# Two more LRU channel groups in the first mixer slot, the first norm in halves, and a bfloat16 copy of the down weights made in memory

## The edit

Start: the first four tiles are scaled and shifted by halves of 512 columns (`dve_first`). Slot 0: groups 2 and 3 of the LRU path are moved here from slots 2 and 3, with buffers of their own (`xc2`, `xc3`, `gl2`, `gl3`), and so is the scaling of tile 5; tile 1 gets a rotary table of its own, loaded early. Background: the parts of `dve_bg` that release bank 5 become `dve_bg_out`; it runs after the mask and before the gate product in slots 0 to 4, and before the mask from slot 5 on. Down weights: in slots 3 to 13 a DMA copies 256 rows of `w_dn` from DRAM to DRAM, float32 to bfloat16; the loads at the end of the mixer read that copy.

```diff
+    at(st, "xc2", [128, 512])
...
+    at(st + 8192 + 2048, "tab1", [128, 2, 8, 64])
...
 def sp_program(e, G, B, S, F):
...
+    e.wait_ge(S["h0"], 1)
+    e.dma_start(out=B["tab1"][:], in_=G["c_rope"][cols(1)]).then_inc(S["d_tab1"], 16)
...
 def pe_slot(e, B, S, F, tau):
...
-    if T != 1:
+    if T == 0 or T >= 4:
         pe_L1(e, B, S, F, T)
     pe_x(e, B, S, F, tau + 4)
     pe_qkT(e, B, S, F, T)
     if T == 0:
         pe_qk(e, B, S, F, 1)
-        pe_L1(e, B, S, F, 1)
+        for i in (1, 2, 3):
+            pe_L1(e, B, S, F, i)
...
 def act_slot(e, B, S, F, tau, c):
...
     if T == 0:
-        act_L1(e, B, S, F, 1)
+        act_square(e, B, S, F, 5, B["h"][:])
+        for i in (1, 2, 3):
+            act_L1(e, B, S, F, i)
...
+def dve_first(e, B, S, F, T, half, c):
+
+    k, bank = cols(half, 512), "23"[half]
+    x = xbuf(B, T)
+    e.wait_ge(S["free" + bank], F.up(bank, "gs", half))
+    e.wait_ge(S["rr"], T + 1)
+    i = e.scalar_tensor_tensor(x[:, k], x[:, k], B["rstd"][:, T:T + 1], B["gs_row"][:, k], ALU.mult, ALU.mult)
...
+    e.tensor_tensor(B["he%d" % T][:, k], x[:, k], B["sh_row"][:, k], ALU.add).then_inc(S["h0"], 1)
...
 def dve_slot(e, B, S, F, tau, c):
...
-    dve_scale(e, B, S, F, tau + 4)
     if T != 1:
+        dve_scale(e, B, S, F, tau + 4)
         dve_rope(e, B, S, F, T)
...
-    if T != 1:
+    if T == 0 or T >= 4:
         dve_conv(e, B, S, F, T, c)
     if T == 0:
         dve_rope(e, B, S, F, 1)
         dve_conv(e, B, S, F, 1, c)
+        dve_scale(e, B, S, F, 5)
+        dve_conv(e, B, S, F, 2, c)
+        dve_conv(e, B, S, F, 3, c)
     if tau >= 1:
         dve_fin(e, B, S, F, tau - 1, c)
-    if tau in BG_EARLY:
-        dve_bg(e, B, S, F, tau, c)
+    if tau >= 5:
+        dve_bg_out(e, B, S, F, tau)
...
+    if tau < 5:
+        dve_bg_out(e, B, S, F, tau)
     sg = B["sg%d" % (T % 2)]
...
 def pool_slot(e, G, B, S, F, tau, c):
...
+    if 3 <= tau <= 13:
+        pool_cast(e, G, S, tau - 3)
...
 def wdn_rows(G, a, b):
 
-    return G["w_dn"].rearrange("(m p) n -> p m n", p=128)[:, a:b, :]
+    return G["dn_scr"].rearrange("(m p) n -> p m n", p=128)[:, a:b, :]
+
+
+def pool_cast(e, G, S, q):
+
+    e.dma_start(out=G["dn_scr"][cols(q, 256), :], in_=G["w_dn"][cols(q, 256), :]).then_inc(S["d_cast"], 16)
...
 def pool_ffn(e, G, B, S, F, c):
...
+    e.wait_ge(S["d_cast"], 16 * 11)
     e.dma_start(out=B["wdn_hi"][:, 0:7, :], in_=wdn_rows(G, 8, 15)).then_inc(S["d_dn0"], 16)
```

More of the change, by code:

```diff
@@ L98 @@
     + ["dve", "act", "pool"]
-    + ["d_ident", "d_vfm", "d_c", "d_xs", "d_mask", "d_rot", "d_sst", "d_tab", "d_xt", "d_xe0", "d_xe1", "d_xe2", "d_xe3",
+    + ["d_ident", "d_vfm", "d_c", "d_xs", "d_mask", "d_rot", "d_sst", "d_tab", "d_tab1", "d_cast", "d_xt", "d_xe0", "d_xe1", "d_xe2", "d_xe3",
        "d_w0", "d_w1", "d_w2", "d_w3", "d_wri", "d_wout"] + ["d_win%d" % j for j in range(6)]
@@ L150, in declare @@
     dout("o_cfsT", [128, NFF, 2, NS])
+    d["dn_scr"] = nc.dram_tensor("dn_scr", [DFF, D], BF16, kind="Internal").ap()
     d["x1_scr"] = nc.dram_tensor("x1_scr", [SEQ, D], F32, kind="Internal").ap()
@@ L279, in allocate @@
         at(st + 4096 * i, "xr%d" % i, [128, D])
+    at(st, "xc2", [128, 512])
+    at(st + 2048, "xc3", [128, 512])
+    at(st + 4096, "gl2", [128, 512])
+    at(st + 8192 + 6144, "gl3", [128, 512])
+    at(st + 8192 + 2048, "tab1", [128, 2, 8, 64])
     at(st, "wc4", [128, 4, 8, 128], BF16)
@@ L323, in xbuf, with lbuf @@
     return B["xe%d" % T] if T < 4 else B["xt"]
+def lbuf(i):
+    return i if i < 4 else i % 2
 def xsem(S, T):
@@ L411, in sp_slot @@
         sp_load_S(e, G, B, S, tau - 11)
-    if tau + 1 < NT:
-        e.wait_ge(S["rot"], tau + 1)
+    if 1 <= tau and tau + 1 < NT:
+        e.wait_ge(S["rot"], 1 if tau == 1 else tau + 1)
         e.dma_start(out=B["tab"][:], in_=G["c_rope"][cols(tau + 1)]).then_inc(S["d_tab"], 16)
@@ L568, in pe_x @@
     if T < 4:
-        e.wait_ge(S["h0"], T + 1)
+        e.wait_ge(S["h0"], T + 5)
     else:
@@ L997, in act_L1 @@
     k = i % 4
-    if i >= 2:
+    if i >= 4:
         e.wait_ge(S["cat"], i - 1)
@@ L1002, in act_L1 @@
     o = VFM["clw"][0] + k * 4 + 3
-    e.activation(B["xc%d" % (i % 2)][:], B["ps2"][:, :], AF.Identity, scale=B["vfm"][:, o:o + 1],
+    e.activation(B["xc%d" % lbuf(i)][:], B["ps2"][:, :], AF.Identity, scale=B["vfm"][:, o:o + 1],
                  bias=V(B, "clb")[:, k:k + 1]).then_inc(S["xci"], 1)
     e.wait_ge(S["full3"], F.up("3", "L1", i))
-    e.activation(B["gl%d" % (i % 2)][:], B["ps3"][:, :], AF.Gelu_apprx_tanh).then_inc(S["free3"], 1)
+    e.activation(B["gl%d" % lbuf(i)][:], B["ps3"][:, :], AF.Gelu_apprx_tanh).then_inc(S["free3"], 1)
 def act_gn(e, B, S, F, T):
@@ L1048, in act_slot @@
     e.activation(B["sg%d" % (T % 2)][:], B["ps1"][:, :], AF.Tanh, scale=0.5).then_inc(S["tg"], 1)
-    if tau + 5 < NT + 4:
+    if 1 <= tau and tau + 5 < NT + 4:
         act_square(e, B, S, F, tau + 5, B["h"][:])
@@ L1199, in dve_program @@
                                    ALU.mult).then_inc(S["gsmh"], 1)
[L1200 to L1204, removed]
+    for half in range(2):
+        for T in range(4):
+            dve_first(e, B, S, F, T, half, c)
     for tau in range(NT):
@@ L1221, in dve_ada @@
                     over(V(B, "b_ada")[:, 4 * hb:4 * hb + 4], 17), ALU.add).then_inc(S["free5"], 1)
+def dve_first(e, B, S, F, T, half, c):
[4 more added lines that the diff above has]
+    i = e.scalar_tensor_tensor(x[:, k], x[:, k], B["rstd"][:, T:T + 1], B["gs_row"][:, k], ALU.mult, ALU.mult)
+    if half == 1:
+        i.then_inc(S["hs"], 1)
+        e.wait_ge(S["hs"], T + 1)
+    else:
+        e.wait_ge(S["dve"], c(i))
+    e.tensor_tensor(B["he%d" % T][:, k], x[:, k], B["sh_row"][:, k], ALU.add).then_inc(S["h0"], 1)
 def dve_scale(e, B, S, F, T):
-    if T == 0:
-        e.wait_ge(S["free3"], F.up("3", "gs", 1))
     if T == NT:
@@ L1236, in dve_fin @@
     s, k = divmod(i, 4)
-    u, ig, xc = B["u"], B["ig"], B["xc%d" % (i % 2)]
+    u, ig, xc = B["u"], B["ig"], B["xc%d" % lbuf(i)]
     e.wait_ge(S["sqr"], i + 1)
@@ L1254, in dve_rope @@
     e.wait_ge(S["full01"], F.up("01", "qk", T))
-    e.wait_ge(S["d_tab"], 16 * (T + 1))
+    if T == 1:
+        e.wait_ge(S["d_tab1"], 16)
+    else:
+        e.wait_ge(S["d_tab"], 16 * max(T, 1))
     if T >= 1:
@@ L1260, in dve_rope @@
     m2 = B["m2"][:, :].rearrange("p (h t d) -> p h t d", h=8, t=2)
-    cos, sin = B["tab"][:, 0], B["tab"][:, 1]
+    tab = B["tab1" if T == 1 else "tab"]
+    cos, sin = tab[:, 0], tab[:, 1]
     e.tensor_tensor(m1, v, cos.unsqueeze(2).broadcast_to([128, 8, 2, 64]), ALU.mult)
@@ L1309, in dve_conv @@
     s, k = divmod(i, 4)
-    xc = B["xc%d" % (i % 2)]
+    xc = B["xc%d" % lbuf(i)]
     e.wait_ge(S["xci"], i + 1)
@@ L1355, in dve_ret @@
     e.tensor_tensor(B["ret%d" % (t % 2)][:], B["gn"][:], B["sg%d" % (t % 2)][:], ALU.mult).then_inc(S["ret"], 1)
-BG_EARLY = (5, 6, 7, 10)
 def dve_slot(e, B, S, F, tau, c):
@@ L1389, in dve_slot @@
     e.scalar_tensor_tensor(sg[:], sg[:], 1.0, B["ps1"][:, :], ALU.add, ALU.mult).then_inc(S["free1"], 1)
-    if tau not in BG_EARLY:
-        dve_bg(e, B, S, F, tau, c)
+    dve_bg(e, B, S, F, tau, c)
     if 11 <= tau <= 14:
@@ L1395, in dve_slot, with dve_bg_out @@
         dve_x1(e, B, S, F, tau - 5, 0)
-def dve_bg(e, B, S, F, tau, c):
+def dve_bg_out(e, B, S, F, tau):
     if tau in ADA_SLOT:
         dve_ada(e, B, S, F, ADA_SLOT[tau])
-    if tau == 6:
-        e.wait_ge(S["free5"], F.up("5", "ada", 9))
-        e.scalar_tensor_tensor(B["gsf"][:], B["modT"][:, 4, :, 16], 1.0, V(B, "g_ffn"), ALU.add, ALU.mult).then_inc(S["gsf"], 1)
     if tau == 1:
@@ L1406, in dve_bg @@
         e.tensor_scalar(B["s_ms"][:], B["ps5"][:, 0:NS], 1.0 / D, EPS, ALU.mult, ALU.add).then_inc(S["free5"], 1)
-    if tau == 2:
-        e.wait_ge(S["s_rs"], 1)
-        dve_s_norm(e, B, S, "xsT", 0, "g_mix", c).then_inc(S["s_h"], 1)
     if tau == 7:
@@ L1412, in dve_bg @@
         e.tensor_copy(B["s_xl"][:].rearrange("p a b -> p (a b)"), B["ps5"][:, 0:4 * NS]).then_inc(S["s_xl"], 1)
[L1413 to L1416, removed]
     if tau == 10:
@@ L1423, in dve_bg @@
         e.tensor_copy(B["s_qT"][:].rearrange("p h b -> p (h b)"), B["ps5"][:, 0:4 * NS]).then_inc(S["free5"], 1)
+def dve_bg(e, B, S, F, tau, c):
+    if tau == 6:
+        e.wait_ge(S["free5"], F.up("5", "ada", 9))
+        e.scalar_tensor_tensor(B["gsf"][:], B["modT"][:, 4, :, 16], 1.0, V(B, "g_ffn"), ALU.add, ALU.mult).then_inc(S["gsf"], 1)
+    if tau == 2:
+        e.wait_ge(S["s_rs"], 1)
+        dve_s_norm(e, B, S, "xsT", 0, "g_mix", c).then_inc(S["s_h"], 1)
+    if tau == 8:
+        dve_s_rope(e, B, S, F, c)
+    if tau == 9:
+        dve_s_conv(e, B, S, c)
+    if tau == 10:
         pr = B["s_proj"]
@@ L1784, in pool_cat @@
         e.wait_ge(S["full" + done], F.up(done, "O", 4 * (s - 2) + 3))
-    e.tensor_tensor(B["catl%d" % (s % 2)][:, k, :], B["xc%d" % (i % 2)][:], B["gl%d" % (i % 2)][:], ALU.mult).then_inc(S["cat"], 1)
```

(3 more changed lines are left out.)

## What the kernel has to compute

```python
h = rmsnorm(x, g_mix) * (1.0 + scale_m) + shift_m        # scale, shift, gates from silu(c) @ w_ada
q, k, v, g_ret, x_lru, g_lru = jnp.split(h @ w_in, offs, axis=-1)
o, s_ret = retention(rotary(q), rotary(k) * 128 ** -0.5, v, s_ret)      # 4 heads, chunks of 128
ret_out = silu(g_ret) * normalise(o)
xc, _ = causal_dwconv(x_lru, s_conv_lru, conv_lru_w, conv_lru_b)        # width 4
hl, _ = rg_lru(xc, s_h, pos, w_r, b_r, w_i, b_i, lam)                   # gated scan
x = x + gate_m * (concat([ret_out, hl * gelu(g_lru)]) @ w_out)
h = rmsnorm(x, g_ffn) * (1.0 + scale_f) + shift_f
uc, _ = causal_dwconv(h @ w_up_conv, s_conv_ffn, conv_ffn_w, conv_ffn_b)   # width 3
x = x + gate_f * ((gelu(uc) * (h @ w_up_gate)) @ w_down)                # w_down 2816 x 1024
y = rmsnorm(x, g_final)
```

## Baseline

| | before |
|---|---|
| time, median of 3 | 991.27 us (991.04 to 992.43) |
| profiled execution | 992.78 us |
| its span, slowest core (4) | 990.9 us (the cores: 975.6 to 990.9) |
| TensorE busy | 874.5 us (88%) |
| VectorE busy | 566.9 us (57%) |
| ScalarE, GpSimd busy | 428.4 us (43%), 284.5 us (29%) |
| DMA | 108.94 MB, mean 110 GB/s |

### One profiled run, no edit

One profiled execution on the slowest core, in us unless ns is written; L12 is line 12 of the kernel. 1 busy time (PEld: TensorE's weight loads), 2 busy tenths in 40 slices (PEclk: granted clock), 3 DMA queues, 4 the chain that ended last, 5 costly groups with the idle time before them and its releaser, 6 DMA issues.

```text
span 990.9 us, 16200 instructions; the slowest of 8 cores (975.6 to 990.9 us)
## 1 busy us (share of the span) xinstructions
PE 874.5 (88%) x5244; PEld 427.3 (43%) x5244; DVE 566.9 (57%) x1001; ACT 428.4 (43%) x719; POOL 284.5 (29%) x400
## 2 busy tenths in 40 slices
PE   0466978799898899999999889999999999999996
PEld 0433444345444444544445554444444444444442
DVE  0164575677989587776454532566426663366643
ACT  3125665677767474564133312343324433233310
POOL 4121543455456453453114022011231102300000
PEclk9988877799999998888888879999999999999999
DMA  8999843435554455699999953310152002330002
GB/s 209 172 184 178 178 89 85 86 86 128 112 118 99 136 164 146 172 177 149 188 244 181 167 106 75 76 43 0 26 135 77 22 1 65 85 106 23 1 23 85
DMA packets 51906, 108.94 MB, mean 110 GB/s; under 512 B 10336, under 2 KB 20208, under 8 KB 50544
## 3 DMA queue, kind: packets, MB, share of 16 engines
q0 software_dynamic: 19920, 53.22, 33.6%
q1 hardware_dynamic: 31904, 54.68, 17.4%
HBM read 124.60 MB, written 21.82 MB: 148 GB/s over the span
## 4 chain that ended last, share of the span: by engine, by line
PE 72%; DVE 13%; issue 6%; DMA 5%; ACT 2%; DVEq 1%; POOL 1%; SPq 0%; POOLq 0%; ACTq 0%
PE ps L851 16%; PE ps L823 14%; PE ps L819 13%; PE ps L584 10%; PE ps L700 6%; DMA sb_wada<-w_ada 3%; PE ps L596 2%; PE ps L776 2%; DMA sb_tab<-c_rope 1%; PE ps L562 1%; DVE sb_ac L1535 1%; DVE sb_m L1262 1%; ACT sb_ac L1112 1%; PE ps L737 1%; PE ps L576 1%
## 5 line engine op out<-in xcount | busy, mean ns | idle before, releaser
L823 PE MATMUL ps<-sb_hT,sb_wg 128*128 128x512 bf16 x704 | 171.9, 388 | 4.4 <-DVE sb_aT L1545 3.0
L819 PE MATMUL ps<-sb_hT,sb_wc 128*128 128x512 bf16 x704 | 172.4, 390 | 0.0
L1535 DVE SCALAR_TENSOR_TENSOR sb_ac<-ps,sb_vfm,sb_ac 128x511 f32<-128x511 f32 (+1 forms) x176 | 131.9, 749 | 56.1 <-ACT sb_ac L1112 39.5
L584 PE MATMUL ps<-sb_win,sb_hT 128*128 128x512 bf16 x512 | 133.2, 419 | 3.7 <-DVE sb_m L1264 2.7
L823 PEld LDWEIGHTS ps<-sb_hT,sb_wg 128*128 128x128 bf16 x704 | 65.7, 99 | 103.7 <-issue 49.9
L1111 ACT ACTIVATE sb_ucar<-ps 128x2 f32<-128x2 f32 x88 | 15.2, 172 | 214.3 <-PE ps L819 214.3
L819 PEld LDWEIGHTS ps<-sb_hT,sb_wc 128*128 128x128 bf16 x704 | 70.0, 100 | 85.7 <-issue 18.1
L851 PE MATMUL ps<-sb_wdn_hi,sb_aT 128*128 128x512 bf16 x448 | 103.0, 382 | 0.0
L1734 POOL TENSOR_TENSOR sb_h<-sb_xt,sb_sh_row 128x1024 bf16<-128x1024 f32 x28 | 68.6, 2451 | 59.1 <-DVE sb_xt L1232 44.0
L584 PEld LDWEIGHTS ps<-sb_win,sb_hT 128*128 128x128 bf16 x512 | 53.0, 106 | 75.2 <-issue 38.0
L1571 DVE TENSOR_TENSOR sb_yt<-ps,sb_gate_f 128x512 f32<-128x512 f32 x32 | 21.8, 690 | 108.1 <-PE ps L851 62.6
(11 more groups left out here) (252 smaller groups left out, 1300.4 us busy)
## 6 DMA issues: line engine op xcount, KB each, us to landing
sb_wada<-w_ada POOLq DMA_DIRECT2D x12, 1024.0 KB, 11.3
sb_tab<-c_rope SPq DMA_DIRECT2D x16, 512.0 KB, 5.9
sb_xt<-x_scr SPq DMA_DIRECT2D x16, 512.0 KB, 4.1
yp<-sb_yt SPq DMA_DIRECT2D x15, 512.0 KB, 5.0
sb_xt<-xp SPq DMA_DIRECT2D x12, 512.0 KB, 5.5
sb_win<-w_in POOLq DMA_DIRECT2D x6, 1024.0 KB, 47.8
sb_x1t<-xp POOLq DMA_DIRECT2D x12, 512.0 KB, 6.1
x_scr<-sb_x1t SPq DMA_DIRECT2D x12, 512.0 KB, 6.8
```

Of the source, the lines that this page charges most:

```text
L584: i = e.matmul(ps, hT[:, kc, cols(T % 4)], B["win%d" % j][:, kc, :], start=kc == 0, stop=kc == 7)
L819: i = e.matmul(B["ps" + bu][:, :], wc[:, c, kc, :], B["hT0"][:, kc, :], start=kc == 0, stop=kc == 7)
L823: i = e.matmul(B["ps" + bg][:, :], wg[:, c, kc, :], B["hT0"][:, kc, :], start=kc == 0, stop=kc == 7)
L1535: i = e.scalar_tensor_tensor(ac[:, sh:512], B["ps" + bu][:, 0:512 - sh], B["vfm"][:, o:o + 1], ac[:, sh:512], ALU.mult, ALU.add)
```

## On the chip

Change in run time: +1.2%.

The change made the kernel slower: 1005.78 us median of 4 runs (999.94 to 1072.52) against 991.15 us before; the ratio is 1.0119, with a 95% interval of 1.0061 to 1.0177. One of the four runs was disturbed and stands in the median; the ratio leaves it out.

What follows compares the result with a forecast made beforehand. TensorE was taken as nearly full from about slot 5, with DMA saturated too at the mixer's end; the first slots wait. Terms 8 - 6.7 - 9 - 1.5 - 1 = -10 us, discounted a little: 982.5 us, range 975 to 990.

Steps and rivals of the forecast that it cites:

- the halves at the start: Start of the kernel: scaling and shifting the first tiles by halves was worth about 1 us.
- Slots 2 and 3 lose some 4.5 us each: Slots 2 and 3: each loses a moved group and part of the 2.23 us background wait, 9 us in all.
- The prediction's discount for a clock that falls as the slots get denser: Whole sum: the -10 us is discounted a little, since the granted clock may fall in denser slots.
- I put slot 0 at some 8 us longer: Slot 0: groups 2 and 3 serialise over one bank, so the value projection begins near 93 us, not 85.14.
- the groups fill a hole: Slot 0: groups fill the hole of VectorE's 11.37 us table wait, of which TensorE felt 2.73 us.
- Slot 1 loses 6.7 us, slot 4 some 1.5 us: Slot 1 loses its 5.19 us wait and about 1.5 us of background waits; slot 4 loses about 1.5 us.
- The waits named: VectorE's waits: 5.19 us in slot 1 for shifted tile 5, 2.23 us in slot 2 for the background result.
- The copy counts 0: End of the mixer: moving DMA traffic to slots with engines 0.38 busy counts 0, with a little upside.
- the reason given: End of the mixer: TensorE had no idle time before the saturated stretch's matmuls, so the copy gains 0.
- The rival named in the prediction: Slot 0 held up 12 us or more, or copies delaying GpSimd's queue: about 995 us; slower had chance 0.11.

## Review

### Why the prediction was wrong

Forecast was 982.5 us, 10 us of gain at the start of the kernel and nothing for the copy. Measured was a loss of 1.2%. **The main cause is the move of LRU groups 2 and 3 from slots 2 and 3 into slot 0.** With these two groups alone put back, the changed kernel took 988.85 us beside 1005.01 us with them moved (ratios to the kernel before 0.9910 and 1.0087); without the bfloat16 copy the same step took the kernel from 995.56 to 982.64 us (1.0042 and 0.9914). By the ratios the move costs 13 to 18 us; everything else in the change together gains 0.9%.

In the profiled executions, each slot is counted from the first gate matmul of the LRU path in it, in us:

| | before | changed | changed, groups back | no copy | no copy, groups back |
|---|---|---|---|---|---|
| longest wait for the first adaLN weights | 23.7 | 25.7 | 26.4 | 26.0 | 22.8 |
| slot 1 begins at | 90.50 | 100.68 | 90.94 | 103.81 | 85.26 |
| slot 1 | 19.64 | 15.78 | 14.34 | 15.79 | 14.62 |
| slot 2 | 21.89 | 22.32 | 22.53 | 22.04 | 22.21 |
| slot 3 | 27.64 | 25.81 | 25.51 | 27.32 | 25.75 |
| slot 4 | 25.24 | 24.32 | 22.42 | 22.35 | 24.65 |
| slot 5 begins at | 184.91 | 188.91 | 175.74 | 191.31 | 172.49 |

The first row differs between executions of one kernel (25.7 and 27.0 us in two profiles of the changed kernel); it is a part of each later start.

Against the kernel before, term by term of the forecast (us; the start counted from the last adaLN matmuls to the first projection, slot 0 from its second LRU group to slot 1):

| term | forecast | measured |
|---|---|---|
| the halves at the start | -1 | +0.9 (16.9 against 16.0) |
| slot 0 | +8 | +7.7 (19.4 against 11.7): 12.3 for the groups, 4.6 less by the early table |
| slot 1 | -6.7 | -3.9 |
| slots 2 and 3 | -9 | -1.4 |
| slot 4 | -1.5 | -0.9 |

What slots 1 to 4 were to give back was forecast at 17.2 us and came to 6.2 us.

**"Slots 2 and 3 lose some 4.5 us each": this step failed most.** They lose nothing by the move: 22.3 and 25.8 us with the groups moved away, 22.5 and 25.5 us with the groups in them. (The 1.4 us against the kernel before come with the groups put back as well.) The prediction took a group's 3.62 us of TensorE and 2.45 us of VectorE as time of the slot. The chain of waits shows why they are not. Slot 2 with the groups put back (start, duration, work), the chain and then three rows of ScalarE's timeline:

```profile
116.05 0.89 DVE sb_stats L1330 x4
...
118.23 0.75 DVE sb_xc L1348
...
122.48 1.27 DVE sb_xc L1274
...
124.92 2.06 PE ps L576 x8
127.06 0.61 ACT sb_gate_m L970
```

```profile
116.34 1.28 ACT L1020 ACT_TABLE_LOAD   x1 [0.93 <-PE ps L610]
...
124.06 0.63 ACT L1038 ACTIVATE sb_catr<-ps 128x512 bf16<-128x512 bf16 x1
127.06 0.60 ACT L970 ACTIVATE sb_gate_m<-ps 128x512 f32<-128x512 f32 x1 [2.37 <-PE ps L576]
```

Slot 2 of the changed kernel:

```profile
126.66 0.90 DVE sb_stats L1332 x4
...
128.51 1.05 POOL sb_rs L1839
...
129.69 0.72 POOL sb_mr L1841
...
130.57 1.10 POOL sb_nb L1843
...
132.16 0.63 ACT sb_gn L1029 x2
133.19 1.03 ACT sb_hT L985
134.23 0.49 ACT sb_v_bf L1061
134.73 1.28 ACT L1065
...
138.15 0.50 ACT sb_gate_m L971
```

From the retention's statistics to the gate's row there are two ways. One goes through VectorE's convolution and scan and then TensorE; with the groups put back it is the longer one, 127.06 - 116.05 = 11.0 us. The other goes through GpSimd's powers and ScalarE's queue; it was done at 124.69 us there, after 8.6 us, and ScalarE then stood 2.37 us for TensorE. So 2.4 us of the slot could have been won at most. In the changed kernel the second way is the longer one and takes 138.15 - 126.66 = 11.5 us, because it grew by 2.9 us. Of these, 1.28 us are the load of an activation table (the row L1065 without a tile): the group's gelu had brought it on early, at 116.34 us, beside the rotary, and with the group gone it stands in the second way. Another 1.4 us are two small rows of GpSimd, 0.71 and 1.09 us by its timeline where they took 0.20 and 0.19 us with the groups put back; why is not shown. Slot 3 has the same rows. So the slot is as long as before.

TensorE's part of the group had also stood in a gap. In slot 2 the group filled the time of the rotary on VectorE; moved away, it leaves a wait of 2.35 us there. The matmuls behind the gap then ran slower; neither set the length of this slot, which the second way did. Stretches of that slot (duration, then busy time of TensorE, weight loads, VectorE, ScalarE, GpSimd; granted clock, DMA share, GB/s) in the changed kernel, rotary and then value projection:

```profile
122.60:127.40 4.80, 1.83 (x29) 1.54 (x28) 4.30 (x8) 0.00 (x0) 1.18 (x1) 1.00 1.11 166
127.40:132.70 5.30, 5.30 (x23) 2.15 (x21) 4.00 (x12) 1.92 (x4) 3.88 (x6) 0.68 0.70 211
```

and the same two stretches with the groups put back:

```profile
111.50:116.60 5.10, 5.10 (x41) 2.93 (x40) 4.12 (x7) 1.04 (x2) 1.40 (x1) 1.00 1.03 157
116.60:120.40 3.80, 3.80 (x26) 1.95 (x24) 3.37 (x11) 3.15 (x5) 1.43 (x3) 1.00 1.01 229
```

After a rotary stretch in which TensorE was busy 1.83 of 4.80 us, the mean granted clock of the projection was 0.68, a mix of the levels of 1.2 and 2.4 GHz, and its 16 matmuls took 5.30 us; after one filled by the group it was 1.00, and they took 3.62 us. Of the 3.62 us taken out, 2.35 us came back as a wait and 1.68 us as slower matmuls. The Trainium skill, page "TensorE: Matmul & The Clock Gate", Part 1, says of the clock that "the default state is throttled, and activity releases the throttle". These two slots agree (0.68 after the idler stretch, 1.00 after the busy one). One such stretch does not decide it, though: in slot 3 of the changed kernel without the copy TensorE was busy 0.58 of 3.70 us for the rotary, and the same projection still ran at 1.00, in 3.62 us. The prediction's discount for a clock that falls as the slots get denser went the other way here.

**"I put slot 0 at some 8 us longer", as the groups fill a hole: the net number is near, its parts are wrong.** There was no hole left to fill: the change's own early table closes it. With the groups put back, the value projection follows the group before it at once:

```profile
83.81 3.62 PE L610 MATMUL ps<-sb_hT,sb_win 128*128 128x512 bf16 x16
87.27 3.62 PE L598 MATMUL ps<-sb_win,sb_hT 128*128 128x512 bf16 x16
```

From that group's start to slot 1 it took 7.1 us there and 11.7 us in the kernel before. These 4.6 us are what the early table gives, above all the wait of 2.73 us and the slower projection behind it (5.30 against 3.62 us), and the forecast did not count them apart. With the groups moved it took 19.4 us: the groups hold slot 0 up by 12.3 us, which is two groups of 3.6 us and two waits, 3.12 and 1.92 us, for the convolution that frees their one bank. In the changed kernel without the copy it was 13.9 us, as one group took 5.27 us. This hold-up, with nothing given back by slots 2 and 3, is the price of the move.

**"Slot 1 loses 6.7 us, slot 4 some 1.5 us": right in kind, slot 1 too large.** Slot 1 fell by 3.9 us (15.78 against 19.64), with the groups put back by 5.3 us. The waits named are gone or smaller: that of 5.19 us for the shifted tile, and in slot 2 that for the background, from 2.23 to 0.48 us; a wait of 3.24 us for ScalarE stands in slot 1 instead. Slot 4 fell by 0.6 to 2.9 us in the four profiles; the spread goes with the 16 matmuls of its first projection, which took 3.6 us in the two short ones and 5.3 and 5.7 us in the others. The halves at the start were to give 1 us and cost 0.9 us. With the move left out and no copy, the kernel took 982.64 us, close to the forecast of 982.5 us; with a gain from the table that was not counted and a loss from the halves, that agreement is luck.

**"The copy counts 0": right with the groups put back, open with them moved.** The plain load does not unload the end of the mixer: the DMA engines' share is 1.07 at 500 to 525 us (1.05 before). The last 2048 KB of down weights land in 29.2 us instead of 43.0, but TensorE did not wait for them. That TensorE had no idle time there, the reason given, no longer held: it stood up to 6.1 us for up weights. The copies did delay GpSimd's other transfers (the adaLN weights landed in 16.9 us at the median against 11.3), but after the start TensorE has no wait for those. The copy alone on the kernel before gave 1.0022 (0.9992 to 1.0053), and on the kernel with the groups back it changed nothing (0.9910 against 0.9914). With the groups moved it may cost 4 to 8 us: 1.0087 (1.0051 to 1.0124) and 1.0119 (1.0061 to 1.0177) with it, 1.0042 (1.0017 to 1.0066) without, 1.0030 (1.0013 to 1.0048) with all copies ahead of slot 11; the intervals meet or nearly meet, and the chips differ. In the changed kernel TensorE's waits for the state loads of slots 12 to 14 go with copies that stand beside them (9.2 and 9.5 us; 1.2 us with early copies, 1.6 us with none), but the copy alone on the kernel before had only 1.9 us of them, and the kernel with the groups put back had 6.6 us at no measurable cost. Why they would come or count in one and not in the other stays open.

The rival named in the prediction, a hold-up of slot 0 of 12 us or more that is not paid back, is what happened. Its price of about 995 us is what the changed kernel took without the copy (995.56 us); with the copy it took some 10 us more.

### What to carry to other kernels

Work that stands in a stage is not the stage's length: before moving it out, follow the second way from the stage's start to its end, for that is what remains, and ask what the work did for it (here it brought on a table load early). Work that fills another engine's wait is nearly free where it is, and costs its full time, with the waits for its buffers, in a place where it stands ahead of the next stage. A change of many parts is best timed part by part: here one part of 13 to 18 us hid a gain of 8 to 9 us.

### What the runs showed of the hardware that was not expected

Taking matmuls out made the ones behind them slower: the same 16 matmuls took 5.30 us at a granted clock of 0.68 behind a stretch with TensorE busy 1.83 of 4.80 us, and 3.62 us at 1.00 behind a full one. Over slots 2 and 3 of all profiles, the projection took 3.62 us in all eight cases with a group before it, and 4.9 to 5.3 us in seven of the eight without. Loading the down weights without conversion reads half the bytes from memory, but their first piece of 1792 KB landed in 36.6 us against 38.0 us before (45.6 us in the changed kernel without the copy), in a stretch where the DMA engines were saturated either way; the pieces behind it gained more (24.8 against 32.4 us, 29.2 against 43.0 us). A copy from DRAM to DRAM with conversion, 512 KB written, landed in 7.9 us at the median, and eleven of them in slots 3 to 10, where they raised the DMA engines' share (0.69 over 160 to 340 us, 0.47 without copies), cost nothing that could be measured (ratio 1.0030 against 1.0042 without).
